# Decay products as exponentials of a running sum, with a changed start, scatter and last scaling, in a one-layer hybrid encoder kernel

### Which function is being tuned?

```python
xn = rmsnorm(x, norm_mix)
pA, pB, pC, pD = split(xn @ w_in)
y = concat([rwkv7_mixer(pA), chunk_band_attention(pB), diff_attention(pC), short_conv_mixer(pD)])
x = x + y @ w_out
x = x + hier_moe(rmsnorm(x, norm_ffn))       # 32 experts, top group of 4, then top 2 of its 8
return rmsnorm(x, norm_final)

def rwkv7_mixer(p, ...):                     # 8 heads of 64
    w = -softplus(-(w0 + tanh(w_lo) @ w2)) - 0.5
    decay = exp(-exp(w))                     # = exp(-exp(-0.5) * sigmoid(w0 + ...))
    a = sigmoid(a0 + a_lo @ a2);  kk = normalised(k * k_k);  k = k * (1 + (a - 1) * k_a)
    # per token: state = state * decay + (state @ -kk) * (kk * a) + v k^T;  y = state @ r
    ...

def hier_moe(x, ...):
    for e in range(32):
        h = silu(x @ w_gate[e]) * (x @ w_up[e])          # 2048 -> 256
        out = out + combine[:, e:e+1] * (h @ w_down[e])  # 256 -> 2048
```

### What was edited?

1. Decay. Before: the exponential of the log-decay is taken on ScalarE, the scan on VectorE multiplies, Pprev is a shifted copy, Pinv a reciprocal on VectorE. After: the scan sums the log-decay inside each chunk, and ScalarE takes three exponentials of the sum: shifted (Pprev), negated (Pinv), plain (Pc).
2. Start. The norm weight comes as 16 rows and is transposed on TensorE; only the identity is loaded at first, and the other constants are asked for later; all 18 parameter loads are issued after the second rsqrt; the squares of the second row block are shared by ScalarE and VectorE; seven instead of six banks are used for the transposes of x.
3. Experts. The scatter's column blocks alternate between banks 0, 1 and 4, 5, and two are issued together before a quarter of the gate; the first gate starts when its first piece of input is there.
4. End. For the second row block GpSimd multiplies by the norm weight, and ScalarE scales by the rsqrt and writes; the first row block stays on VectorE.
5. A semaphore is merged with another, and one split of the low part is moved ahead of the rows of `ylo_done`.

```diff
@@ sync
-                    sp.wait_ge(s["go"], (2, 4, 5, 6)[2 * m + half])
+                    sp.wait_ge(s[("go", "sq3_done")[m]], 2 * half + (2, 10)[m])
@@ gpsimd
-            early = len(loads) // 4
-            for dst, src in loads[:early]:
-                pool.dma_start(dst, src).then_inc(par_ld, 16)
             rsqrt(st[:, 0:1])
             rsqrt(st[:, 1:2])
-            for dst, src in loads[early:]:
+            for dst, src in loads:
                 pool.dma_start(dst, src).then_inc(par_ld, 16)
...
-            for m in range(NM):
-                rsqrt(st[:, m:m + 1])
+            pool.wait_ge(s["route_done"], 1)
+            more = pool.value_load(ovi[0:1, 0:1], min_val=0, max_val=1)
+            p_ = more * (2 * NGR * (ROUNDS - 1)) + (2 * NGR - 1)
+            pool.wait_ge(gain3_ld, 16)
+            for n in range(4):
+                cols_ = slice(n * 512, (n + 1) * 512)
+                pool.wait_ge(s["sct_ev"], p_ * 8 + (n + 1))
+                step(G.tensor_tensor(x2z[:, cols_], x2n[:, 1, cols_], gain3[:, cols_], ALU.mult), s["z_done"])
+                if n == 1:
+                    rsqrt(st[:, 0:1])
+            rsqrt(st[:, 1:2])
@@ scalar
-            act.dma_start(const[:, :], A["const"]).then_inc(const_ld, 16)
-            act.dma_start(gain1, cols(A["norm_mix"])).then_inc(gain_ld, 16)
+            act.dma_start(const[:, 0:P], A["const"][:, 0:P]).then_inc(const_ld, 16)
+            act.dma_start(gain_nat, A["norm_mix"].rearrange("l (t p) -> (l t) p", p=P)).then_inc(gain_ld, 16)
...
+            act.wait_ge(x_ld[1], 16)
+            step(A_(xsq[:, 1, 0:DM // 2], xs[:, 1, 0:DM // 2], ACT.Square, accum_out=st[:, 2:3]), s["sq1_done"])
+            act.dma_start(const[:, P:], A["const"][:, P:]).then_inc(const_ld, 16)
+            act.wait_ge(gain_ld, 17)
+            A_(gain1, PJ[0][:, 0:KT], ACT.Copy).then_inc(gain_ld, 1)
+            act.wait_ge(gain_ld, 18)
...
-            act.wait_ge(s["decay_done"], 1)
-            step(A_(decay, decay, ACT.Exp), s["scan_ready"])
             step(A_(lam[:, 2:4], lam[:, 0:2], ACT.Exp), s["lam_exp"])
-            advance(2)
+            act.wait_ge(s["kr_done"], 2)
+            flat = [t.rearrange("p a b -> p (a b)") for t in (Pprev, Pinv, Pc)]
+            step(A_(flat[0][:, 1:], flat[2][:, 0:AT * SEQ - 1], ACT.Exp), s["scan_ready"])
+            advance(1)
+            step(A_(flat[1], flat[2], ACT.Exp, scale=-1.0), s["scan_ready"])
+            advance(1)
+            step(A_(flat[2], flat[2], ACT.Exp), s["scan_ready"])
+            advance(1)
             act.wait_ge(s["kkn_ps"], 1)
...
-            act.wait_ge(s["kr_done"], 2)
-            copy(Pprev.rearrange("p a b -> p (a b)")[:, 1:], Pc.rearrange("p a b -> p (a b)")[:, 0:AT * SEQ - 1], s["scan_ready"])
...
+            act.wait_ge(s["rstd_done"], NRSTD)
+            for n in range(4):
+                cols_ = slice(n * 512, (n + 1) * 512)
+                act.wait_ge(s["z_done"], n + 1)
+                step(A_(x2n[:, 1, cols_], x2z[:, cols_], ACT.Copy, scale=st[:, 1:2]), s["sq3_done"])
@@ tensor
+            pe.wait_ge(gain_ld, 16)
+            nc.tensor.transpose(PJ[0][:, 0:KT], gain_nat, ident[0:KT, 0:KT]).then_inc(gain_ld, 1)
             pe.wait_ge(s["diag0_done"], 1)
-            for b in range(6):
+            for b in range(7):
                 x_transpose(b, 0)
...
                     for t in range(8 * (c % 2), 8 * (c % 2) + 8):
+                        if first and st_ == 0 and c == 0 and t % 4 == 0:
+                            pe.wait_ge(s["ga_ev"], t // 4 + 1)
...
-                        if n:
-                            pe.wait_ge(s["sct_ev"], q * 8 + (2 * n + m - 9))
-                        scatter(nxt, m, bank[m], yg[:, n % 2])
+                        if n >= 2:
+                            pe.wait_ge(s["sct_ev"], q * 8 + (2 * n + m - 11))
+                        scatter(nxt, m, bank[4 * (n % 2) + m], yg[:, n % 2])
...
                 scatters(0)
+                scatters(1)
                 gate_up(0, 1)
-                scatters(1)
                 if not first:
                     gate_up(0, 2)
                 scatters(2)
+                scatters(3)
                 gate_up(0, 3)
-                scatters(3)
@@ vector
-            step(V.tensor_tensor_reduce(xsq[:, 1, :], xs[:, 1, :], xs[:, 1, :], 1.0, 0.0, ALU.mult, ALU.add, st[:, 1:2]))
+            half = slice(DM // 2, DM)
+            step(V.tensor_tensor_reduce(xsq[:, 1, half], xs[:, 1, half], xs[:, 1, half], 1.0, 0.0, ALU.mult, ALU.add, st[:, 1:2]))
+            v.wait_ge(s["sq1_done"], 2)
+            step(TT(st[:, 1:2], st[:, 1:2], st[:, 2:3], ALU.add))
...
-            step(V.memset(chunk_start, 0.0))
+            flat = [t.rearrange("p a b -> p (a b)") for t in (decay, chunk_start, Pc)]
+            step(V.memset(chunk_start, 1.0))
+            step(V.memset(flat[1][:, 0::CH], 0.0))
             v.wait_ge(s["lora_ev"], 8)
-            step(TS(decay, decay, -0.5 * DECAY_C, -0.5 * DECAY_C, ALU.mult, ALU.add), s["decay_done"])
+            step(TS(decay, decay, -0.5 * DECAY_C, -0.5 * DECAY_C, ALU.mult, ALU.add))
+            step(V.tensor_tensor_scan(flat[2], flat[1], flat[0], 0.0, ALU.mult, ALU.add), s["kr_done"])
...
-            v.wait_ge(s["scan_ready"], 1)
-            step(V.tensor_copy(flat[1][:, 0::CH], flat[0][:, 0::CH]))
-            step(V.memset(flat[0][:, 0::CH], 0.0))
-            split_lo(1)
-            step(V.tensor_tensor_scan(flat[2], flat[0], flat[1], 0.0, ALU.mult, ALU.add), s["kr_done"])
-            split_lo(1)
+            split_lo(2)
...
-            v.wait_ge(s["scan_ready"], 2)
-            step(V.memset(flat[3][:, 0::CH], 1.0))
-            split_lo(1)
-            for c in range(AT):
-                step(V.reciprocal(Pinv[:, c, :], Pc[:, c, :]))
-                if c == 1:
-                    split_lo(1)
-            split_lo(1)
+            step(V.memset(flat[1][:, 0::CH], 1.0))
+            split_lo(3)
...
             for n in range(4):
+                if n == 2:
+                    variance3(1)
                 cols_ = slice(n * 512, (n + 1) * 512)
                 STT(x2n[:, 0, cols_], bank[n][:, :], st[:, 0:1], gain3[:, cols_], ALU.mult, ALU.mult).then_inc(s["go"], 1)
-            variance3(1)
-            v.wait_ge(s["rstd_done"], step.count[s["var_ready"]])
-            for half in range(2):
-                cols_ = slice(half * 1024, (half + 1) * 1024)
-                STT(x2n[:, 1, cols_], x2n[:, 1, cols_], st[:, 1:2], gain3[:, cols_], ALU.mult, ALU.mult).then_inc(s["go"], 1)
```

More of the change, by code:

```diff
@@ L115, in build @@
         xs, xsq, gain1, diag = at(112, NM, DM), at(128, NM, DM), at(144, KT), at(144.25, NM, P)
+        gain_nat = at(145.5, P)[0:KT, :]
         relt, relx = at(80, 2 * REL + 1)[0:8, :], at(82, 512)[0:8, :]
@@ L150, in build @@
         yg2, sq_dump, x2n, gain3 = at_r("yg2", 160, 2, 2, 512), at(144, 512), at(112, NM, DM), at(176, DM)
+        x2z = at(128, DM)
         e32 = at(178.75, NM, NGR, NEX)
@@ L214, in build, with x_bank @@
         K, PJ = bank[:6], bank[6:]
+        def x_bank(b):
+            return (K + [PJ[1], K[0]])[b]
         rel_dram = nc.dram_tensor("rel_scratch", [8, 512], f32)
@@ L234, in build @@
             sq1_done diag0_done diag1_done halves_zero knorm_done prep var_ready rstd_done xt_ready xhi_done xlo_done
-            pool_ones tanhA sgA lora_ps lora_ev kkn_ps g_ev decay_done scan_ready
+            pool_ones tanhA sgA lora_ps lora_ev kkn_ps g_ev scan_ready
             prep_done nat_ps nat_ev gram_ps gram_ev n_ev bon_ps bon_ev ct_done t1_ps t1_ev xu_ps xu_ev
@@ L238, in build @@
             gnw_done sc_ps sm_done ex_done pn_done pt_ps pt_ev o_ps osq_done yc_done oT_ps dconv0 dconv1
-            wo_ev sq_done x2p_done x2o_done tx_ps txa_ev txb_ev lgm_ps rw_scaled gate_half logit_dif exp_done goh_done h_half
+            wo_ev sq_done x2p_done x2o_done tx_ps txa_ev txb_ev lgm_ps rw_scaled gate_half logit_dif exp_done z_done h_half
             rank_ps total_ps keys_done cw_done coef_half route_done low_used high_used sel_done ga_ps ga_ev coef_ps coef_ev th_done h_done
@@ L446, in build @@
         NPAR = 18
+        NRSTD = 2 * NM + NCH + 3
         @block.gpsimd
@@ L561, in _ @@
             step(A_(diag[:, 0, :], ident, ACT.Copy, scale=st[:, 0:1]), s["diag0_done"])
+            act.wait_ge(x_ld[1], 16)
[4 more added lines that the diff above has]
+            act.wait_ge(gain_ld, 18)
             def x_high(b):
-                if b == 0:
-                    act.wait_ge(gain_ld, 16)
                 act.wait_ge(s["xt_ready"], b + 1)
@@ L569, in x_high @@
                     t = 2 * b + j
-                    A_(xTr[:, 0, t, :], K[b % 6][:, j * SEQ:(j + 1) * SEQ], ACT.Copy,
+                    A_(xTr[:, 0, t, :], x_bank(b)[:, j * SEQ:(j + 1) * SEQ], ACT.Copy,
                        scale=gain1[:, t:t + 1]).then_inc(s["xhi_done"], 1)
@@ L889, in x_transpose @@
                 for t in (2 * b, 2 * b + 1):
```

(52 more changed lines are left out.)

### What did one profiled run look like?

The page is one execution under the profiler, slowest core; times in us unless marked ns, Lnnn a source line. Parts: engine busy times, 40 slices in busy tenths (PEclk is TensorE's granted clock), DMA queues, the critical chain, the costliest instruction groups (busy, mean ns, idle before and its releaser), DMA issues.

```text
span 998.2 us, 18216 instructions
## 1 busy us (share of the span) xinstructions
PE 964.3 (97%) x8062; PEld 745.5 (75%) x8062; DVE 448.4 (45%) x700; ACT 278.4 (28%) x450; POOL 73.8 (7%) x81
## 2 busy tenths in 40 slices
PE   5999899999998999999999999999999999999995
PEld 5999899999998999988887656566565656556552
DVE  4758957444465558674434123141323224141314
ACT  4555432223225456545530000010001000010003
POOL 5010002214010000340000000000000000000000
PEclk9999989999999999999999999999999999999998
DMA  9775534223343444679987999999999999999992
GB/s 269 206 250 169 165 109 146 87 87 91 123 127 99 146 136 127 233 247 397 369 311 292 379 396 428 427 426 429 428 429 423 427 429 425 428 425 428 426 399 113
DMA packets 85010, 285.80 MB, mean 286 GB/s; under 512 B 5900, under 2 KB 57176, under 8 KB 71616
## 3 DMA queue, kind: packets, MB, share of 16 engines
q1 hardware_dynamic: 80896, 279.98, 73.1%
q0 software_dynamic: 1824, 4.04, 1.6%
q10 hardware_dynamic: 2208, 0.57, 0.3%
HBM read 280.36 MB, written 4.22 MB: 285 GB/s over the span
## 4 chain that ended last, share of the span: by engine, by line
PE 89%; DVE 5%; DMA 2%; issue 1%; SPq 1%; ACT 1%; DVEq 0%; POOL 0%; ACTq 0%; POOLq 0%
PE bank L928 24%; PE bank L1317 23%; PE bank L1339 10%; PE bank L1289 6%; PE bank L945 3%; PE bank L947 3%; PE bank L946 3%; PE bank L881 2%; DMA arena<-in_w_in 2%; PE bank L1299 2%; PE bank L1358 1%; PE bank L1300 1%; PE bank L1044 1%; SPq L365 1%; PE bank L1216 1%
## 5 line engine op out<-in xcount | busy, mean ns | idle before, releaser
L928 PE MATMUL bank<-xTr,hi 128*128 128x256 f32 x1344 | 251.3, 288 | 3.7 <-DVE ring_r L1516 3.7
L1317 PE MATMUL bank<-arena 128*64 128x256 f32 x2048 | 232.3, 381 | 1.0 <-DVE arena L1927 1.0
L1516 DVE TENSOR_TENSOR ring_r<-arena,hi 128x1024 fp32r<-128x1024 f32 x132 | 163.7, 1250 | 131.4 <-ACT hi L609 129.4
L928 PEld LDWEIGHTS bank<-xTr,hi 128*128 128x128 f32 x1344 | 210.5, 193 | 10.7 <-DVE ring_r L1516 5.1
L1317 PEld LDWEIGHTS bank<-arena 128*64 128x64 f32 x2048 | 144.5, 137 | 82.1 <-issue 15.0
L928 PE MATMUL bank<-xTr,ring_r 128*128 128x256 f32 x672 | 190.7, 284 | 0.0
L609 ACT ACTIVATE hi<-arena 128x1024 fp32r<-128x1024 f32 x132 | 138.9, 1061 | 116.6 <-PE bank L928 81.2
L928 PEld LDWEIGHTS bank<-xTr,ring_r 128*128 128x128 f32 x672 | 129.6, 193 | 0.0
L1339 PE MATMUL bank<-arena,const 128*64 128x512 f32 x448 | 100.8, 597 | 0.0
L1923 DVE TENSOR_TENSOR arena<-arena,bank 128x512 f32<-128x512 f32 x60 | 63.9, 1111 | 40.6 <-PE bank L1300 40.6
L1339 PEld LDWEIGHTS bank<-arena,const 128*64 128x64 f32 x448 | 30.3, 137 | 54.5 <-issue 52.0
(11 more groups left out here) (309 smaller groups left out, 947.3 us busy)
## 6 DMA issues: line engine op xcount, KB each, us to landing
arena<-in_expert_w_up SPq DMA_DIRECT2D x30, 2048.0 KB, 20.6
arena<-in_expert_w_gate SPq DMA_DIRECT2D x29, 2048.0 KB, 22.5
arena<-in_w_in SPq DMA_DIRECT2D x50, 1024.0 KB, 5.3
arena<-in_expert_w_down SPq DMA_DIRECT2D x24, 2048.0 KB, 21.2
arena<-in_w_out SPq DMA_DIRECT2D x16, 1024.0 KB, 8.8
arena<-in_expert_w_down SPq DMA_DIRECT2D x14, 1024.0 KB, 13.3
arena<-in_expert_w_gate SPq DMA_DIRECT2D x6, 1024.0 KB, 6.6
arena<-in_expert_w_up SPq DMA_DIRECT2D x4, 1024.0 KB, 9.5
```

What stands on the lines that cost most here:

```text
L928: ins = MM(PJ[n % 2][:, h * U:(h + 1) * U], a, b, start=h + q + tt + k == 0, stop=h == 1 and q == 3 and tt == 3 and k == 2)
L1317: ins = MM(bank[7 if last and st_ else 2 + st_][CAP * a:CAP * a + CAP, c // 2 * U:(c // 2 + 1) * U], xg[:, t, CAP * a:CAP * a + CAP], slot ...
L1516: TT(ring_r[:, n % 2, q, :], ring[:, n % 2, q, :], hi[:, g % NHI, :].bitcast(f32), ALU.subtract).then_inc(s["lo_done"], 1)
```

### What were the times without the change?

| | before |
|---|---|
| median of 3 runs | 998.23 us (995.63 to 998.45) |
| the profiled execution's own time | 1000.01 us |
| its span in the profile | 998.2 us |
| TensorE matmuls busy | 964.3 us (97%) |
| VectorE busy | 448.4 us (45%) |
| ScalarE busy | 278.4 us (28%) |
| GpSimd busy | 73.8 us (7%) |
| data moved | 285.80 MB, mean 286 GB/s |
| mean granted TensorE clock | 0.992 |

### What did the forecast say?

It took transfers to bound the start until 34 us and VectorE 87 to 130 us, with TensorE never waiting long in the expert part. Savings of 0.5 + 3.5 + 1.7 + 0.5 = 6.2 us gave 992.0 us, range 987 to 997.

### Faster or slower?

Faster: a run takes 1.4% less time than it did.

The kernel after the change takes 984.9 us, median of 4 runs (983.93 to 986.42); the kernel before took 998.34 us beside it, median of 4 runs (995.63 to 999.86). The ratio is 0.9863, with a 95% interval of 0.9849 to 0.9877, so 13.7 us less (12.3 to 15.1). The profiled execution took 983.93 us and spans 981.7 us.

The account below looks back on a forecast made before the run.

Parts of the forecast that it names:

- the expert part: Expert part: TensorE never stands waiting long; new scatter bank pairs and an earlier gate start put at 0 to 0.5 us.
- The decay products: 87 to 130 us: VectorE is the limit; four reciprocals, 6.9 us together, leave it; 3.5 us of idle time saved.
- half of the clock's cost: 130 to 140 us: granted clock of 0.65 after TensorE's idle time costs about 3.4 us; half, 1.7 us, taken as saved.
- The scatter: Expert part: new bank pairs for the scatter, put together with the earlier gate at 0 to 0.5 us.
- The start: Until 34 us: freed transfer time and VectorE's wait for later parameter loads expected to cancel to about 0.5 us saved.
- The end: Second row block's last scaling: two products, 2.5 us, become four ScalarE copies, GpSimd multiplying before the rsqrt; about 0.5 us saved.

### Why was the prediction wrong?

The prediction said 992.0 us, with 987 to 997; the kernel took 984.9 us. The direction was right, and the time lies below the range. Two steps failed. The prediction listed TensorE's idle time only up to 130 us, and so had no term for a wait of 3.0 us at 302 us that the change removes, which is worth 5.1 us. And it put the expert part at 0 to 0.5 us, with nothing in the sum, because TensorE does not wait there; it saved 3.9 us of busy time. So of the 13.7 us measured, 5.8 are the new decay products, which were foreseen, 5.1 the moved split and 3.9 the scatter, each measured alone. Term by term:

- The decay products. The prediction said that VectorE limits TensorE until 130 us, that four reciprocals would leave it, and that 3.5 us of idle time and 1.7 us of slow clock would be saved. This was right: with the decay part alone the kernel took 993.84 us beside 999.64, 5.8 us less by the ratio (4.2 to 7.5). TensorE's idle time between 80 and 130 us fell from 4.6 to 1.3 us, and from a matmul at 45 us to the first that needs the vectors of the RWKV mixer it is 3.7 us less. ScalarE with its additional exponential nowhere held up TensorE there. That half of the clock's cost was a fair size is luck, as no reason was given for the half: the slow clock costs nothing in some runs and all of 3.4 us in others. In six traces with the old decay part the next stretch lasted 161.1 to 164.5 us, mean 162.6, and in the one with the new decay part alone 161.0. That the new part removes the slow clock for good rests on this trace and that of the whole change (161.3 us), and two of the six with the old part had none either.

- The moved split: the term that was missing, and one of the two largest. The change moves one weight split of VectorE ahead of two subtractions, and the prediction did not weigh it, though in the kernel before TensorE waited 3.0 us at 302 us for exactly this split, its longest wait for any split. With that one instruction moved alone the kernel took 993.88 us beside 999.64, 5.1 us less by the ratio (3.2 to 7.0). VectorE works in program order: its two subtractions waited for a transpose of TensorE and a copy of ScalarE, and the split that TensorE needed next stood behind them. The idle time of 3.0 us was followed by a slow clock in five of the six traces that kept it. The stretch around it, from the first scores of the band attention to its first values, took 22.4 us before (21.0 to 23.6 in the six) and 17.9 us with the split moved.

- The scatter. The prediction put it at 0 to 0.5 us, since TensorE never waits long in the expert part. That is true and beside the point: what was saved is not waiting but work. In the kernel before TensorE is busy for 399.8 of the 400 us from 540 to 940 us, and a return trip between 128-column and 64-column matmuls costs 0.35 us of that busy time. Two scatters issued together drop one such trip, 14 times. With the new banks and the new order alone the kernel took 996.26 us beside 999.64, 3.9 us less by the ratio (1.9 to 5.8); with the banks alternated but the order kept it took 998.65 beside 999.08, ratio 0.9998. The transfers of the weights did not take the gain back, but nothing is left of their slack: the last piece of weights, which landed some 4 us ahead of TensorE's last product before, now lands as TensorE starts it. The earlier first gate adds 0.85 us in the pair of traces (113.05 us from the first matmul on w_out to the first gate before, 112.20 after); it was not run by itself.

- The start. The prediction expected 0.5 us, from freed transfer time that is largely cancelled by the later parameter loads. With the new start alone a matmul at 45 us starts 1.1 us earlier in the trace, while the timed runs say ratio 0.9999 (0.9987 to 1.001), which neither shows nor excludes it. The reason given holds in part: VectorE's wait for the last parameter vector grew from 2.1 to 2.9 us (3.3 us with the whole change), while ScalarE's for w_in fell from 7.0 to 0.5 us (2.1).

- The end. The prediction took 0.5 us as saved. With the last scaling shared alone the ratio is 1.0009 (0.9997 to 1.0021). The step that failed is that GpSimd's products would be done before the rsqrt: they take 1.27 us each, and the last one, from 987.07 us, kept the rsqrt waiting from 987.24 to 988.41 us; ScalarE's four copies then took 2.98 us in place of 2.48 on VectorE.

The four parts and the moved split, each alone, sum to 5.8 + 5.1 + 3.9 + 0.1 - 0.9 = 14.0 us; the whole change brings 13.7 us. The earlier first gate is not in this sum. Each of the three large terms is uncertain by 1.6 to 2.0 us, so the times could not show that two parts need each other by less than that. The traces say more: the stretch ahead of the RWKV vectors is 3.7 us shorter with the decay part alone and with the whole change, the one around the moved split 4.5 us in both, and the expert part 4.5 us with the scatter alone and 5.3 us with the whole change, where the 0.85 us of the first gate come in.

One thing stays open: with the new scatter TensorE stands idle ahead of the last scatter, 1.1 us with the scatter alone and 1.5 us with the whole change, and in no kernel with the old one. In the whole change the profile puts it down to the last of VectorE's four subtractions, but the first scatter needs only the first of them. It appears in the same two kernels in which the last piece of weights lands only with TensorE's last product. Whether one comes of the other was not tried.

### What carries over to other kernels?

List every wait of the limiting engine before weighing a change, and look at each instruction that the change moves: an in-order engine that makes an operand for TensorE should make it before it turns to anything that waits for TensorE itself. An engine that never waits can still lose time: count how often TensorE changes between matmul shapes of different column width, and put the matmuls of one kind together. And where work is moved to another engine at the end, price it with that engine's rows and ask what stands behind it in its queue.

### What did the runs show of the hardware that was not expected?

The granted clock after the same idle time is not the same from run to run. Behind 4.6 us of idle time between 80 and 130 us, in pieces of at most 1.6 us, the stretch from 130 to 140 us ran at 0.65 and 0.67 in one trace and at 1.00 in two others, with three in between, and it cost 0 to 3.4 us. Behind 3.0 us of idle time in one piece at 302 us the clock fell in five of six traces. Here are 5 us of the one with the banks alone, where it fell, and of the one with only the last scaling changed, where it did not:

```profile
305.00:310.00 5.00, 5.00 (x27) 4.44 (x27) 2.22 (x7) 0.19 (x1) 0.00 (x0) 0.68 0.00 0
```

```profile
305.00:310.00 5.00, 5.00 (x40) 4.54 (x39) 3.56 (x9) 1.51 (x6) 0.00 (x0) 1.00 0.01 2
```

The kernel before spread over 995.63 to 999.86 us in its four runs, the whole change, without most of these pieces of idle time, over 983.93 to 986.42 us; four runs each are too few to call it the steadier one. The timed runs here can't tell a change of 1 us in a kernel that has this idle time, as their intervals are 1.1 to 1.4 us wide on each side even with ten executions; it was read from the place of the same matmul in two traces.
